# A norm that writes x in the experts' row order, and gate and up weights dealt in two runs of four rows

### Which function is being tuned?

```python
lg = xf @ w_rg + b_rg                       # 4 groups
g_star = argmax(lg)                         # top-1 group
pe = softmax((xf @ w_re + b_re)[g_star])    # 8 experts in it
v, idx = top_k(pe, 2)
w = p_grp * v / sum(v)
...
h = silu(xb @ w_gate[eb]) * (xb @ w_up[eb])   # 32 experts, 1024 x 512 each
y[tok] += (h @ w_down[eb]) * w                # 512 x 1024 each
```

### Which lines change?

The first norm of each layer now leaves x in another column order: within each half of 512 columns, original column `4p + k` is written to position `128k + p`. It first writes the centred and scaled x to a scratch area, and the second multiply-add reads that in order and stores with a stride of 128 elements (`dealt`). Gate, up and router rows are dealt to match: partition `p` gets rows `4p..4p+3` of each half, that is two runs of 8 KB for gate and up where there was one of 16 KB. Down is loaded as before. The gather takes 128 adjacent columns as its stationary operand, and `alpha_x` reads its moving operand with the stride of 128 elements and writes the banks in the natural column order. The second norm of a layer is unchanged.

```diff
@@ -209,9 +209,13 @@
                     parts += 3
             return 16 * parts
 
-        def x_every(t, c):
-
-            return x_tok[:, t, :].rearrange("q (p k) -> q k p", k=KT)[:, c, :]
+        def dealt(x):
+            return x.rearrange("q (k p) -> q p k", k=4)
+        def natural(x):
+            return x.rearrange("q (p k) -> q p k", k=4)
 
         def gb_view(L, which):
             lo = GB[which]
@@ -243,8 +247,9 @@
             def expert_srcs(L, e):
                 g, u, d = a[f"l{L}_expert_w_gate"], a[f"l{L}_expert_w_up"], a[f"l{L}_expert_w_down"]
                 if type(e) is int:
-                    return [w[e].rearrange("(p k) c -> p k c", p=128) for w in (g, u, d)]
-                return [w[bass.ds(e, 1)].rearrange("o (p k) c -> p (o k) c", p=128) for w in (g, u, d)]
+                    return [w[e].rearrange("(h p k) c -> p h (k c)", h=2, p=128) for w in (g, u)] + [d[e].rearrange("(p k) c -> p k c", p=128)]
+                return ([w[bass.ds(e, 1)].rearrange("o (h p k) c -> p (o h) (k c)", h=2, p=128) for w in (g, u)]
+                        + [d[bass.ds(e, 1)].rearrange("o (p k) c -> p (o k) c", p=128)])
 
             sp.dma_start(ident, a["consts"][:, C_ID:C_ID + 128]).then_inc(S["ident_loaded"], 16)
             sp.dma_start(x_tok[:, :, :], a["x"][0].rearrange("(t p) d -> p t d", p=128)).then_inc(S["x_loaded"], 16)
@@ -382,7 +387,7 @@
                     pool.wait_ge(S["qT_ps"], 4)
                     pool.wait_ge(S["sc_cmp"], 2)
                 load_gb(L, 0)
-                pool.dma_start(wr, a[f"wr{L}"].rearrange("(k p) n -> p k n", p=128)).then_inc(S["router_loaded"], 16)
+                pool.dma_start(wr.rearrange("p (h k) n -> p h (k n)", h=2), a[f"wr{L}"].rearrange("(h p k) n -> p h (k n)", h=2, p=128)).then_inc(S["router_loaded"], 16)
                 pool.dma_start(rbias[:, :], bcast(a[f"br{L}"], 36)).then_inc(S["rbias_loaded"], 16)
                 pool.wait_ge(S["resid_ps"], 8 * L + 4)
                 load_gb(L, 1)
@@ -712,14 +717,14 @@
                 pe.wait_ge(S["pick_ready"], 2 * L + 1)
                 for c in range(KT):
                     for t in range(NT):
-                        last = mm(bank[2 + c // 4][:, 128 * (c % 4):128 * (c % 4) + 128], x_every(t, c),
+                        last = mm(bank[2 + c // 4][:, 128 * (c % 4):128 * (c % 4) + 128], x_tok[:, t, 128 * c:128 * c + 128],
                                   pick[:, t, 0:128], start=(t == 0), stop=(t == NT - 1))
                     if c % 4 == 3:
                         last.then_inc(S["gather_ps"], 1)
 
                 def gather(c):
                     for t in range(NT):
-                        last = mm(bank[GATHER[c]][:, 0:384], x_every(t, c), pick[:, t, 128:512],
+                        last = mm(bank[GATHER[c]][:, 0:384], x_tok[:, t, 128 * c:128 * c + 128], pick[:, t, 128:512],
                                   start=(t == 0), stop=(t == NT - 1))
                     last.then_inc(S["gather_ps"], 1)
                 pe.wait_ge(S["pick_ready"], 2 * L + 2)
@@ -807,7 +812,7 @@
 
                 def alpha_x(t):
                     for h in range(2):
-                        mm(bank[2 * t + h][:, :], alpha, x_tok[:, t, 512 * h:512 * h + 512], start=True, stop=False)
+                        mm(natural(bank[2 * t + h][:, :]), alpha, dealt(x_tok[:, t, 512 * h:512 * h + 512]), start=True, stop=False)
                 pe.wait_ge(S["gather_dve"], 5 * L + 4)
                 pe.wait_ge(S["gather_act"], 5 * (L + 1))
                 alpha_x(0)
@@ -1141,17 +1146,19 @@
                     v.bn_aggr(mv[:, t, :], stats[:, t, :, :].rearrange("p h s -> p (h s)")).then_inc(S["var_ready"], 1)
                     dve.wait_ge(S["var_ready"], 2 * q + t + 1)
                     dve.wait_ge(S[("gb1_loaded", "gb2_loaded")[which]], 32 * (L + 1))
+                    at = ((4112, 5136), (6144, 4096))[L][t]
+                    xc_ = xt if which else w_(at, 1024)
                     for h in range(2):
                         xs = x_tok[:, t, 512 * h:512 * h + 512]
-                        step(v.scalar_tensor_tensor(xs, bank[2 * t + h][:, :] if which else xs, mv[:, t, 0:1], g[:, 512 * h:512 * h + 512],
+                        step(v.scalar_tensor_tensor(xc_[:, 512 * h:512 * h + 512], bank[2 * t + h][:, :] if which else xs, mv[:, t, 0:1], g[:, 512 * h:512 * h + 512],
                                                     ALU.subtract, ALU.mult))
                     dve.wait_ge(S["sd_ready"], 2 * q + t + 1)
                     step(v.reciprocal(rstd[:, t:t + 1], sd[:, t:t + 1]))
                     settle()
                     for h in range(2):
                         cs = slice(512 * h, 512 * h + 512)
-                        v.scalar_tensor_tensor(xt[:, cs], xt[:, cs], rstd[:, t:t + 1], b[:, cs],
-                                               ALU.mult, ALU.add).then_inc(S[("x_half", "x_ready")[h]], 1)
+                        v.scalar_tensor_tensor(xt[:, cs] if which else dealt(xt[:, cs]), xc_[:, cs] if which else natural(xc_[:, cs]),
+                                               rstd[:, t:t + 1], b[:, cs] if which else natural(b[:, cs]), ALU.mult, ALU.add).then_inc(S[("x_half", "x_ready")[h]], 1)
 
             def mixer0():
                 for b in (1, 3):
```

### What does the profiler show before the change?

The page is one execution under the profiler, slowest core; times in us unless marked ns, Lnnn a source line. Parts: engine busy times, 40 slices in busy tenths (PEclk is TensorE's granted clock), DMA queues, the critical chain, the costliest instruction groups (busy, mean ns, idle before and its releaser), DMA issues.

```text
span 1313.8 us, 14217 instructions
## 1 busy us (share of the span) xinstructions
PE 1202.6 (92%) x5380; PEld 552.3 (42%) x5380; DVE 284.0 (22%) x758; ACT 241.5 (18%) x486; POOL 78.3 (6%) x118
## 2 busy tenths in 40 slices
PE   7999999999988998895999799999999998899895
PEld 6867633333333333332446447733333333333331
DVE  3425211111111111113134834211111111111113
ACT  1301211111111111111124632111111111111111
POOL 0000000000000000000001430000000000000000
PEclk9999999999999999997999998999999999999998
DMA  9954478999999999999933025378999999999990
GB/s 358 415 227 160 182 328 359 428 429 429 428 428 429 428 429 428 429 422 378 248 146 124 0 99 227 153 328 359 429 429 429 429 428 429 429 429 428 429 429 36
DMA packets 49489, 444.95 MB, mean 339 GB/s; under 512 B 4000, under 2 KB 8320, under 8 KB 24880
## 3 DMA queue, kind: packets, MB, share of 16 engines
q1 hardware_dynamic: 47728, 439.43, 81.5%
q0 software_dynamic: 1584, 5.04, 1.1%
q10 hardware_dynamic: 144, 0.02, 0.0%
HBM read 443.43 MB, written 1.05 MB: 338 GB/s over the span
## 4 chain that ended last, share of the span: by engine, by line
PE 62%; DMA 30%; DVE 3%; ACT 2%; issue 2%; SPq 1%; POOL 0%; DVEq 0%; ACTq 0%
DMA ring<-in_l_expert_w_up 29%; PE bank L733 21%; PE bank L744 10%; PE bank L504 5%; PE bank L442 4%; PE bank L473 4%; PE bank L753 4%; PE bank L722 2%; PE bank L427 1%; PE bank L715 1%; PE bank L464 1%; ACT work L1068 1%; PE bank L734 1%; PE bank L626 1%; SPq L238 1%
## 5 line engine op out<-in xcount | busy, mean ns | idle before, releaser
L733 PE MATMUL bank<-ring,work 128*64 128x512 f32 x1024 | 452.1, 594 | 51.8 <-DMA ring<-in_l_expert_w_up 51.8
L734 PE MATMUL bank<-ring,work 128*64 128x512 f32 x1024 | 452.9, 595 | 0.0
L733 PEld LDWEIGHTS bank<-ring,work 128*64 128x64 f32 x1024 | 135.3, 137 | 344.2 <-issue 330.8
L744 PE MATMUL bank<-ring,work 128*64 128x512 f32 x512 | 234.0, 600 | 9.7 <-issue 9.7
L745 PE MATMUL bank<-ring,work 128*64 128x512 f32 x512 | 234.1, 600 | 0.0
L1064 ACT ACTIVATE work<-bank 128x512 f32<-128x512 f32 x62 | 67.1, 1083 | 596.7 <-PE bank L734 596.7
L1513 DVE TENSOR_TENSOR work<-work,bank 128x256 f32<-128x256 f32 x64 | 26.9, 421 | 654.5 <-ACT work L1060 654.4
L753 PE MATMUL bank<-work 64*128 64x512 f32 x512 | 127.2, 615 | 9.4 <-DVE work L1539 2.2
L734 PEld LDWEIGHTS bank<-ring,work 128*64 128x64 f32 x1024 | 135.3, 137 | 0.0
L744 PEld LDWEIGHTS bank<-ring,work 128*64 128x64 f32 x512 | 70.3, 139 | 152.0 <-issue 150.5
L400 POOL COPY work<-work 128x512 f32 x62 | 38.2, 616 | 878.5 <-PE bank L734 797.8
(11 more groups left out here) (237 smaller groups left out, 768.2 us busy)
## 6 DMA issues: line engine op xcount, KB each, us to landing
ring<-in_l_expert_w_gate SPq DMA_DIRECT2D x64, 2048.0 KB, 27.6
ring<-in_l_expert_w_up SPq DMA_DIRECT2D x64, 2048.0 KB, 31.6
ring<-in_l_expert_w_down SPq DMA_DIRECT2D x64, 2048.0 KB, 23.6
ring<-in_l_w_in SPq DMA_DIRECT2D x9, 2048.0 KB, 20.0
ring<-in_l_w_out SPq DMA_DIRECT2D x2, 2048.0 KB, 20.5
ring<-in_l_w_out SPq DMA_DIRECT2D x8, 512.0 KB, 18.3
ring<-in_l_w_in SPq DMA_DIRECT2D x2, 1024.0 KB, 8.8
work<-in_l_ln_g POOLq DMA_DIRECT2D x4, 512.0 KB, 8.8
```

Of the source, the lines that this page charges most:

```text
L733: mm(bank[4][0:64, :], window[:, k, :], wg[:, k, :], start=(k == 0), stop=(k == KT - 1))
L734: last = mm(bank[4][64:128, :], window[:, k, :], wu[:, k, :], start=(k == 0), stop=(k == KT - 1))
L744: mm(bank[6][0:64, :], hin[:, k, :], wd[:, k, 0:512], start=(k == 0), stop=(k == 3))
```

### How fast was the old version?

| what | value |
|---|---|
| time, median of 3 | 1315.6 us |
| profiled execution, its own time | 1315.54 us |
| span of that execution | 1313.8 us |
| PE busy | 1202.6 us (92%) |
| DMA rate in the slices of the expert loops | 428 to 429 GB/s |
| PE waiting for `in_l_expert_w_up` | 51.8 us in all |
| ACT copy of a PSUM bank into dense columns (L1068) | 597 ns each |
| DVE second multiply-add of the norm (L1153), 128x512 | 749 ns each |

### Faster or slower?

Change in run time: +0.56%.

The changed kernel takes 1321.55 us (median) against 1314.11 us for the kernel before; the ratio is 1.0056 with a 95% interval of 1.0042 to 1.007, so it is slower by 0.56%. Both medians are of six runs; the kernel before has 1314.11 us here and 1315.6 us above because three more runs were added. The profiled execution has a span of 1319.7 us against 1313.8 us. In the last group of trials (four runs of 4 KB, and both costs taken out) one execution of each kernel, the kernel before among them, was a slow one of 1616.68 to 3176.51 us, which the ratios leave out and the medians count.

The account below looks back on a forecast made before the run. The weight stream was taken to bound the expert loops, gapless from about 202 us. Per layer -4.8 + 4.4 + 0.9 = +0.5 us, +1 us for two; leaning slightly towards cheaper strides gave 1315.5 us, range 1306.0 to 1319.0 us.

Parts of the forecast that it names:

- the weights' shorter runs cost nothing: Gate and up weight loads: shorter runs add no time, as the mixer's 2 KB runs were said to move at 426 GB/s.
- The gather's gain: Gather on TensorE: dense weight loads save 4.3 us and the 384-column instructions 0.5 us, together 4.8 us per layer.
- The moving read of `alpha_x`: `alpha_x` on TensorE: 512 strided columns take about 980 ns instead of 430, adding 4.4 us per layer over 8 instructions.
- The norm's strided stores: First norm on VectorE: may add 0.45 us each; the second token tile's two are on the path, 0.9 us per layer.
- TensorE's work before the gapless stream shifts the end one for one: Before about 202 us, TensorE time saved or lost shifts the whole stage equally; later savings are worth nothing.
- The forecast sum of +1 us: Whole kernel: -4.8 + 4.4 + 0.9 = +0.5 us per layer, +1 us for two layers.

### Why was the prediction wrong?

**The outcome and its main cause.** The change made the kernel slower by 0.56% (1.0042 to 1.007), outside a range that ended at 1319.0 us. The main cause is the shorter runs of the gate and up weights. In the kernel before, with the two runs of 8 KB put in alone, the time rose from 1315.11 to 1320.73 us and the rate in the expert loops fell from 428 to 424 GB/s; in the changed kernel, with one run of 16 KB put back, the time was 1314.66 us and the rate 428 GB/s.

**The step that failed: that the weights' shorter runs cost nothing.** The prediction took it from the window of 45 to 55 us, at 426 GB/s, and called it the mixer's loads in runs of 2 KB. It was not. The timeline of SyncE, which shows start and duration of each load's issue, has the mixer's last load being issued by 34 us, and an expert's gate load after it:

```profile
18.73 2.75 SPq L238 DMA_DIRECT2D ring<-in_l_w_in  x1
21.52 12.25 SPq L238 DMA_DIRECT2D ring<-in_l_w_out  x2
33.82 5.29 SPq L238 DMA_DIRECT2D ring<-in_l_expert_w_gate  x1
```

The queue runs behind its issues: the mixer's loads are about 17 MB in all, which at 387 to 392 GB/s end between 43 and 45 us. What moved at 426 GB/s behind that was an expert's weights in runs of 16 KB. The windows in which the mixer's weights did move tell otherwise (kernel before, with the rate last in each row):

```profile
8.00:18.00 10.00, 10.00 (x43) 8.67 (x42) 5.43 (x28) 1.32 (x3) 0.00 (x0) 1.00 1.05 392
18.00:28.00 10.00, 10.00 (x48) 8.79 (x48) 2.62 (x7) 2.60 (x5) 0.00 (x0) 1.00 1.05 387
28.00:38.00 10.00, 10.00 (x48) 8.81 (x47) 3.86 (x10) 0.60 (x1) 0.00 (x0) 1.00 1.05 390
38.00:43.00 5.00, 5.00 (x25) 4.41 (x24) 0.00 (x0) 3.78 (x8) 0.00 (x0) 1.00 1.05 387
```

The later traces confirm whose bytes the window of 45 to 55 us holds. It fell from 426 to 419 GB/s in the changed kernel and to 407 with four runs of 4 KB, while the rate from 18 to 28 us, where the mixer's loads are the same in all three, stayed at 387.

The trace of the kernel before thus already had the price. At 387 GB/s over 16 engines, 2 KB take an engine 84.7 ns; at 428.5 GB/s (between the 428 and 429 of the slices), 16 KB take 611.8 ns. A straight line through the two is 9.4 ns for a run and 36.8 ns for each KB of 1000 bytes. Each expert has 256 more runs, 16 for each engine, so 0.15 us on top of 14.7 us for its 6.29 MB (gate, up and down), which gives 424 GB/s. That is what the trace of the changed kernel shows, and the same line gives 416 GB/s for runs of 4 KB, which is what that trial showed. For some 27 experts in each of two layers for which the stream is the limit, it comes to 8 us; the two loops measure +3.54 and +3.79 us. The Trainium skill's page "DMA: Bandwidth & Descriptors", in the section "Measured (HBM→SBUF, 128 partitions, SWDGE, issued from GpSimd)", reads about 10.5 ns per packet out of one transfer of 4 KB in 64 packets. The 9.4 ns here are of the same size, but they are the time of one engine for each run of a long stream that SyncE issues, and no run here shows that the two are the same cost. Where the runs lie made no difference to the rate: cut only on the on-chip side, with 16 KB still in one piece of HBM, the kernel took 1322.28 us at 424 GB/s.

**The gather's gain: right.** Forecast: 4.8 us per layer from dense weight loads. The 128-column instructions went from 7.84 to 3.78 us, the 384-column ones from 11.22 to 10.72, together 4.6 us per layer.

**The moving read of `alpha_x`: right in kind, a little too dear.** Forecast: 980 ns for 512 columns at a stride of 128 elements, up from 430, so 4.4 us per layer. Measured: 3.48 us for four, 870 ns each, 3.5 us per layer. The Trainium skill's page "SBUF — State Buffer", in its section "Door 1: The DMA port swizzle", has a note that consecutive accesses need to fall in the same 16-byte line to go at full speed; every access here goes to another line, and the trace agrees for a moving read (430 to 870 ns), a weight load (192 to 335 ns) and a VectorE store (749 to 1102 ns).

**The norm's strided stores: right in kind, a little too dear.** Forecast: 0.45 us more for each (the ScalarE rows it was taken from differ by 0.48), 0.9 us per layer on the path. Measured: 0.35 us for each. On the path, from TensorE's last product of the mixer to its start on the router for the second token tile, the change added 0.62 us in layer 0 (6.17 to 6.79) and 0.65 us in layer 1 (6.14 to 6.79).

**TensorE's work before the gapless stream shifts the end one for one: right.** With `alpha_x` alone put back to dense reads the changed kernel took 1315.62 instead of 1321.55 us, 5.9 us less (6.8 us by the ratios to the kernel before) where the saved work is 7.0 us. With the long runs put back as well it took 1306.23 us, which by the ratio is 9.0 us below the kernel before; the terms as measured, 4.6 less 0.65 us for two layers, make about 7.8, inside the interval of 6.3 to 11.8 us.

**A term that the forecast did not have: the clock.** After the norm of the second token tile TensorE runs 48 small matmuls, 16 for that tile's router and 32 that only keep it busy. In layer 0 they took 7.23 us before and 8.85 us after; the rows give start and duration, first before, then after:

```profile
119.62 1.95 PE bank L699 x16
121.56 5.28 PE bank L427 x32
```

```profile
119.54 3.11 PE bank L704 x16
122.65 5.74 PE bank L432 x32
```

The granted clock over this stretch was 0.76 before and 0.61 after, a mixture of the two levels of 1.2 and 2.4 GHz. Ahead of it TensorE waits for the norm: from 116 to 120 us it was busy for 3.17 us before and 2.54 us after. This goes with the strided norm: eight kernels were profiled, and in layer 0 these matmuls took 7.23 us in all four with the old norm (the kernel before and three that only cut its loads otherwise) and 8.85 us in all four with the new one. It accounts for 1.62 us in layer 0, where the norm adds 0.62 and the mixer ahead ended 0.70 us earlier, together the +1.54 us of the table. In layer 1 the comparison came out the other way, 8.85 us before and 7.22 us after, and there both values occur with either norm; so in the two profiled executions the clock cancels over the kernel. That the longer wait for the norm lowered the clock in layer 0 is likely but not shown, as no trial changed the norm alone. Why the mixer of layer 0, whose code is the same, ended earlier, and what decides the clock in layer 1, stays open.

**The sum.** The terms as measured are -4.6 + 3.5 + 0.65 us per layer, -0.8 us in all; the clock's +1.62 and -1.62 us cancel, and the stream gives +7.3 us. That is 6.5 us, where the two spans differ by 5.9 and the medians by 7.4. The forecast sum of +1 us for everything but the stream fits the trial with the long runs put back, which was within its uncertainty of no change (0.9981 to 1.001).

### What carries over to other kernels?

Where a weight stream has no gaps, count the runs as well as the bytes: here each additional run cost 9 to 10 ns of a DMA engine. Cutting 16 KB into two pieces of 8 KB, which lowered the rate by only 1%, took 6 to 8 us of 1314, most of the 9.1 us that the dense gather gained in two layers. A stride that is taken from one access often reappears in another: the gather's 4.6 us per layer came back as 3.5 us in `alpha_x` and 0.65 us in the norm, so price the place where the permutation is undone as well. And before a window is used as evidence for a kind of transfer, look which transfers it holds; a queue's bytes move well after, not at, the issue.

### What did the runs show of the hardware that had not been expected?

- At the four run lengths tried, the rate of a full stream rises with each one, up to 16 KB: 387 to 392 GB/s at 2 KB, 416 with two thirds of the bytes at 4 KB, 424 with two thirds at 8 KB, 428 to 429 at 16 KB. The DMA share is full, 1.01 to 1.05, in all of them, so it tells nothing of this loss; the GB/s do.
- A piece cut only on the on-chip side, with its source in one piece, costs the same (424 GB/s) as one cut in HBM.
- A float32 moving operand read at a stride of 128 elements took 1.7 ns a column (870 ns for 512), a dense one 0.84 ns.
- The same 48 small matmuls took 7.23 us at a mean granted clock of 0.76 and 8.85 us at 0.61. In layer 0 all four traces with the strided norm had the lower clock and all four with the dense norm the higher one, although the norm lengthened the path by only 0.6 us.
